# RWKV scan: two of four head pairs keep the inverse and the masked scores in the other partition half

**Profile.** How to read it: one execution, slowest core, us unless ns; L and a number is a source line. 1 busy time by engine, 2 the same in 40 slices (tenths; PEclk the granted TensorE clock), 3 DMA queues, 4 the chain that set the end, 5 groups by cost and what they waited for, 6 DMA issues and landing times. The chain is left out here.

```text
span 997.1 us, 16530 instructions; the slowest of 8 cores (977.1 to 997.1 us)
## 1 busy us (share of the span) xinstructions
PE 712.1 (71%) x6710; PEld 434.4 (44%) x6710; DVE 512.4 (51%) x1060; ACT 259.3 (26%) x598; POOL 340.4 (34%) x365
## 2 busy tenths in 40 slices
PE   5869876685999874777877886758581275666575
PEld 2257665363464343766766675656131021111111
DVE  1395877515825687455554655411517943333343
ACT  0544231213213774222332323114210111101111
POOL 0113554200010047355432542211003578846630
PEclk9879999797988976778677768757786599989998
DMA  8954666336013500000000000007923899999990
GB/s 238 319 170 129 194 205 188 108 106 227 19 40 96 200 25 0 3 3 2 3 3 3 3 2 3 2 1 268 346 125 117 271 331 319 332 323 334 326 336 30
DMA packets 38314, 143.27 MB, mean 144 GB/s; under 512 B 6424, under 2 KB 7960, under 8 KB 35296
## 3 DMA queue, kind: packets, MB, share of 16 engines
q1 hardware_dynamic: 19808, 75.11, 23.0%
q0 software_dynamic: 18432, 67.12, 20.3%
HBM read 141.95 MB, written 0.26 MB: 143 GB/s over the span
## 5 line engine op out<-in xcount | busy, mean ns | idle before, releaser
L2695 PE MATMUL ps_y<-v_rows,weighted_token_of 128*64 128x512 f32 x256 | 130.7, 648 | 102.8 <-DMA v_rows<-in_v,slot_expert 57.0
L2650 DVE SCALAR_TENSOR_TENSOR u_rows<-u_rows,h_rows 128x1024 f32<-128x1024 f32 x64 | 78.0, 1228 | 105.5 <-DMA u_rows<-in_u,slot_expert 105.3
L2695 PEld LDWEIGHTS ps_y<-v_rows,weighted_token_of 128*64 128x64 f32 x256 | 33.3, 146 | 199.6 <-issue 147.6
L1125 POOL TENSOR_TENSOR lm<-lt,rwkv_masks 128x256 f32<-128x256 f32 x85 | 58.9, 728 | 145.9 <-ACT lt L1154 145.7
L2641 POOL DMA_INDIRECT u_rows<-in_u,slot_expert x64 | 68.4, 1069 | 98.4 <-DVE slot_expert L2583 68.1
L2641 POOL DMA_INDIRECT v_rows<-in_v,slot_expert x64 | 68.0, 1062 | 40.1 <-PE ps_y L2695 30.7
L632 DVE SCALAR_TENSOR_TENSOR vM<-vM,silu_x 128x1024 f32<-128x1024 f32 x32 | 53.3, 1682 | 28.7 <-DMA vM<-in_ada_rows 28.7
L1202 PE MATMUL ps_rs<-xd,td 64*64 64x64 f32 x1088 | 51.8, 241 | 19.0 <-issue 15.4
L1166 ACT ACTIVATE xd<-ps_rs 128x256 f32<-128x256 f32 x85 | 32.7, 384 | 106.0 <-PE ps_rs L1202 79.2
L1436 DVE TENSOR_TENSOR ti<-ti,ps_rs 128x256 f32<-128x256 f32 x68 | 27.8, 409 | 62.0 <-PE ps_rs L1202 61.9
L1202 PE MATMUL ps_rs<-ti,lm 64*64 64x64 f32 x1088 | 52.9, 249 | 6.5 <-ACT kt L1159 2.0
(11 more groups left out here) (482 smaller groups left out, 1473.5 us busy)
## 6 DMA issues: line engine op xcount, KB each, us to landing
vM<-in_ada_rows SPq DMA_DIRECT2D x32, 512.0 KB, 4.4
wide_ring<-in_w_wide SPq DMA_DIRECT2D x8, 2048.0 KB, 16.3
gate_w<-in_w_wide SPq DMA_DIRECT2D x10, 1024.0 KB, 5.7
win_ring<-in_w_rw SPq DMA_DIRECT2D x14, 512.0 KB, 5.5
fX<-in_ada_w SPq DMA_DIRECT2D x2, 2048.0 KB, 14.8
x_slots<-in_x_slots SPq DMA_DIRECT2D x1, 2048.0 KB, 17.5
h_f<-in_ada_w SPq DMA_DIRECT2D x1, 2048.0 KB, 24.4
ada_row<-in_ada_rows SPq DMA_DIRECT2D x4, 512.0 KB, 20.6
```

Of the source, the lines that this page charges most:

```text
L1125: level_s[g].mark(g_.tensor_tensor(lm[g][:, n], lt[g][:], mask(1 - lanes[g][i].z, M_OFF + n, [P, PAIRS, C]), ALU.mult))
L2650: v.scalar_tensor_tensor(out=u[:, s % RU], in0=u[:, s % RU], scalar=1.0, in1=b.h2_rows[:], op0=ALU.mult, op1=ALU.mult, accum_out=dots[:, s ...
L2695: mm = pe.matmul(ps_y[k][0:TO, :], lhs[:, s // GROUP % 2, s % GROUP], vv[:, s % RV, k * (D // 2):(k + 1) * (D // 2)], start=(s == 0), stop ...
```

**Starting point.**

- median of the timed runs: 999.43 us (996.23 to 1014.99)
- profiled execution: 998.89 us, its slowest core's span 997.1 us
- busy over the span: PE 71%, PE weight load 44%, VectorE 51%, ScalarE 26%, GpSimd 34%
- scan, first to last level product: 398.3 to 664.3 us of the span
- level products at L1202 (ti, lm): 1088 instructions, 52.9 us busy
- level products at L1202 (xd, td): 1088 instructions, 51.8 us busy
- VectorE transposes of ti into td, L1439: 68 instructions, 30.3 us busy

**Task.**

```python
def step(S, inp):
    k_t, v_t, w_t, kk_t, a_t = inp[:5]
    s_kk = jnp.einsum("...vk,...k->...v", S, kk_t)
    S = S * w_t[..., None, :] - s_kk[..., :, None] * (kk_t * a_t)[..., None, :] + v_t[..., :, None] * k_t[..., None, :]
    if need_out:
        return S, jnp.einsum("...vk,...k->...v", S, inp[5])
    return S, None
S, out = lax.scan(step, S0, xs)      # 8 heads of 64, two directions, 256 context and 512 latent tokens
```

**Modification.** For pairs 0 and 1 nothing moves. For pairs 2 and 3, ti and lt (and so lm) of head h lie in partition half 1 - h, while td and xd stay in half h. The level products of these pairs then read rows of one half of the array and write columns of the other, and the heads are taken in the order pair 0, 2, 1, 3. VectorE's transpose between td and ti, which was one instruction, becomes one for pairs 0 and 1 and one per half for pairs 2 and 3, five times per chunk; ScalarE's copy to lt is split in the same way. The level sums lie in two PSUM banks instead of one, pairs 0 and 1 in the first, pairs 2 and 3 in the second, and the sums of level 32 move with them.

```diff
--- before.py
+++ after.py
@@ -699,6 +699,7 @@
 
 HALF_DECAY = 0.5 * DECAY
 LEVELS = [2, 4, 8, 16, 32]
+CROSSED = PAIRS // 2
 M_NEG1_ST, M_STRICT, M_NEG_INCL, M_INCL, M_OFF = 0, 1, 2, 3, 4
 N_MASKS = 4 + len(LEVELS)
 
@@ -1083,6 +1084,22 @@
 
             return slice(h * C + z * C // 2, h * C + (z + 1) * C // 2), slice(z * C // 2, (z + 1) * C // 2)
 
+        def side(m, h):
+
+            h = 1 - h if m >= CROSSED else h
+            return slice(h * C, (h + 1) * C)
+
+        def level_sums(g):
+
+            return psw[g][1][:, :, 0:2 * C]
+
+        def level_form(t):
+            return t[:].rearrange("p (b m) x -> p b (m x)", b=2)
+
+        def last_sums(g):
+
+            return psw[g][1][:, 1, PAIRS * C:2 * PAIRS * C].rearrange("p (m x) -> p m x", x=C)
+
         def bank(g, k, half):
             return psw[g][k][:, half, 0:PAIRS * C].rearrange("p (m x) -> p m x", m=PAIRS)
 
@@ -1151,7 +1168,10 @@
 
                     dve_s[g].wait(act, i, "bt" if lanes[g][i].out else "tt_m")
                     pe_s[g].wait(act, i, "Q")
-                    act_s[g].mark(act.activation(quad(lt[g]), wide(g, 0, KEY), ACT.Copy))
+                    act.activation(lt[g][:, 0:CROSSED], wide(g, 0, KEY)[:, 0], ACT.Copy)
+                    for h in range(2):
+                        m = act.activation(lt[g][side(CROSSED, h), CROSSED:], wide(g, 0, KEY)[side(0, h), 1], ACT.Copy)
+                    act_s[g].mark(m)
                     act_s[g].mark(act.activation(quad(qt[g]), turned_bank(g, 0), ACT.Copy, scale=-0.5))
                 for g in at_work(i):
                     pe_s[g].wait(act, i, "K")
@@ -1163,7 +1183,7 @@
                 for s in LEVELS:
                     for g in at_work(i):
                         pe_s[g].wait(act, i, f"X{s}")
-                        act_s[g].mark(act.activation(xd[g][:], bank(g, 1, 0), ACT.Copy))
+                        act_s[g].mark(act.activation(level_form(xd[g]), level_sums(g), ACT.Copy))
                 for g in at_work(i + 1):
                     values(i + 1, g)
                 in_order = i >= first_slot
@@ -1194,6 +1214,10 @@
             def across(m, h):
                 return m // 2 * 2 + h, m % 2
 
+            def level_heads():
+
+                return ((m, h) for m in (0, CROSSED, 1, CROSSED + 1) for h in range(2))
+
             def part(h):
                 return slice(h * C, (h + 1) * C)
 
@@ -1251,14 +1275,31 @@
 
                 return i >= first_slot and i + 1 < n_turns and len(at_work(i)) > 1
 
+            def level_off(g, n):
+
+                for m, h in level_heads():
+                    rows = side(m, h)
+                    mm = pe.matmul(level_sums(g)[side(0, h), m // 2, m % 2 * C:(m % 2 + 1) * C], lm[g][rows, n, m, :],
+                                   ti[g][rows, m, :], start=True, stop=True)
+                return mm
+
+            def level_on(g):
+
+                for m, h in level_heads():
+                    rows = side(0, h)
+                    mm = pe.matmul(level_sums(g)[side(m, h), m // 2, m % 2 * C:(m % 2 + 1) * C], td[g][rows, m, :],
+                                   xd[g][rows, m, :], start=True, stop=True)
+                return mm
+
             def last_off(i, g):
 
                 z = lanes[g][i].z
-                for m in range(PAIRS):
-                    for h in range(2):
-                        (p, c), (q, d) = half_of(h, z), half_of(h, 1 - z)
-                        mm = pe.matmul(psw[g][1][q, 0, m * C + c.start:m * C + c.stop], lm[g][p, last, m, d], ti[g][p, m, c],
-                                       start=True, stop=True)
+                for m, h in level_heads():
+                    (p, c), (q, d) = half_of(h, z), half_of(h, 1 - z)
+                    at = side(m, h).start + p.start % C
+                    p = slice(at, at + C // 2)
+                    mm = pe.matmul(level_sums(g)[q, m // 2, m % 2 * C + c.start:m % 2 * C + c.stop], lm[g][p, last, m, d],
+                                   ti[g][p, m, c], start=True, stop=True)
                 return mm
 
             def last_turned(i, g):
@@ -1266,8 +1307,7 @@
                 for m in range(PAIRS):
                     for h in range(2):
                         (p, c), (q, d) = half_of(h, z), half_of(h, 1 - z)
-                        mm = pe.matmul(psw[g][1][p, 1, m * C + d.start:m * C + d.stop], xd[g][q, m, c], td[g][q, m, d],
-                                       start=True, stop=True)
+                        mm = pe.matmul(last_sums(g)[p, m, d], xd[g][q, m, c], td[g][q, m, d], start=True, stop=True)
                 return mm
 
             def from_state(i, g):
@@ -1353,13 +1393,13 @@
                         act_s[g].wait(pe, i, "kt")
                     dve_s[g].wait(pe, i, f"ti{LEVELS[n - 1]}" if n else "at" if lanes[g][i].out else "mt")
                     pe.sem_inc(turn, 1)
-                    pe_s[g].mark(each_head(g, 1, 0, lm[g][:, n], ti[g]) if n < last else last_off(i, g))
+                    pe_s[g].mark(level_off(g, n) if n < last else last_off(i, g))
 
                 def on_product(n, g):
                     act_s[g].wait(pe, i, f"x{LEVELS[n]}")
                     dve_s[g].wait(pe, i, f"td{LEVELS[n - 1]}" if n else "td")
                     pe.sem_inc(turn, 1)
-                    pe_s[g].mark(each_head(g, 1, 0, td[g], xd[g]) if n < last else last_turned(i, g))
+                    pe_s[g].mark(level_on(g) if n < last else last_turned(i, g))
 
                 for n in range(last + 1):
                     for g in both:
@@ -1396,6 +1436,16 @@
             small = [P, PAIRS, C]
             four = [P, 2, 2, C]
 
+            def flat(t):
+                return t.rearrange("p m x -> p (m x)")
+
+            def crossing(to, src, to_side, src_side):
+
+                v.transpose(flat(to[:, 0:CROSSED]), flat(src[:, 0:CROSSED]))
+                for h in range(2):
+                    m = v.transpose(flat(to[to_side(h), CROSSED:]), flat(src[src_side(h), CROSSED:]))
+                return m
+
             def inverse(n, g):
                 prep_s[g].wait_last(v, n)
                 gi_s[g].mark(v.reciprocal(ginv[g][:], lanes[g][n].cur))
@@ -1418,7 +1468,7 @@
                     dve_s[g].wait(v, i, "tt_m")
                     dve_s[g].mark(v.tensor_tensor(td[g][:], tm[g][:], b.unit[:].unsqueeze(1).to_broadcast(small), ALU.add))
                     dve_s[g].wait(v, i, "td")
-                    dve_s[g].mark(v.transpose(ti[g][:].rearrange("p m x -> p (m x)"), td[g][:].rearrange("p m x -> p (m x)")))
+                    dve_s[g].mark(crossing(ti[g], td[g], lambda h: side(CROSSED, h), lambda h: side(0, h)))
                     if u.out:
                         dve_s[g].mark(v.tensor_tensor(quad(bt[g]), wide(g, 0, RHO), mask(u.z, M_NEG_INCL, four), ALU.mult))
                 for g in both:
@@ -1433,16 +1483,15 @@
                 for s in LEVELS[:-1]:
                     for g in both:
                         pe_s[g].wait(v, i, f"Y{s}")
-                        dve_s[g].mark(v.tensor_tensor(ti[g][:], ti[g][:], bank(g, 1, 0), ALU.subtract))
+                        dve_s[g].mark(v.tensor_tensor(level_form(ti[g]), level_form(ti[g]), level_sums(g), ALU.subtract))
 
                         dve_s[g].wait(v, i, f"ti{s}")
-                        dve_s[g].mark(v.transpose(td[g][:].rearrange("p m x -> p (m x)"),
-                                                  ti[g][:].rearrange("p m x -> p (m x)")))
+                        dve_s[g].mark(crossing(td[g], ti[g], lambda h: side(0, h), lambda h: side(CROSSED, h)))
                 for g in both:
                     pe_s[g].wait(v, i, f"Y{LEVELS[-1]}")
                     for h in range(2):
                         (p, _), (_, d) = half_of(h, lanes[g][i].z), half_of(h, 1 - lanes[g][i].z)
-                        dve_s[g].mark(v.tensor_tensor(td[g][p, :, d], td[g][p, :, d], bank(g, 1, 1)[p, :, d], ALU.subtract))
+                        dve_s[g].mark(v.tensor_tensor(td[g][p, :, d], td[g][p, :, d], last_sums(g)[p, :, d], ALU.subtract))
                 for g in both:
                     u = lanes[g][i]
                     if u.boundary is not None:
```

**Predicted.** TensorE and the chain of waits bound the levels about equally, VectorE after the change. Per turn +0.5 head, about 0 levels, -0.4 level 32, -0.3 half clock: -0.2 us, times 9 some -2 us; 998 us, range 985 to 1013.

**Effect.** The edit cost 1.4% of the run time.

The kernel with the change took 1013.22 us, the median of 4 runs, against 999.92 us before: a ratio of 1.0137, 95% interval 1.0091 to 1.0183. The ratio and its interval leave out the executions in which the cores of a die showed a lower granted clock and ran longer. The kernel is slower by about 13 us, clear of the noise, and just above the forecast range.

The account below looks back on a forecast made before the run.

Parts of the forecast that it names:

- Products get faster, by a quarter of a microsecond each: Scan levels: a product's 16 weights load in 0.32 us instead of 0.57, shortening a lane's chain by up to 0.5 us.
- VectorE is the limit at 2.4 to 2.7 us a level, so the levels come out even: Levels of both lanes: split transposes need 0.7 to 1.0 us more of VectorE, eating the gain at full clock.
- VectorE's 0.81 idle microseconds as room for the extra work: Levels of both lanes: VectorE's 0.81 us idle per level was set against 0.7 to 1.0 us of added transposes.
- The head of a turn, +0.5 us: Start of each turn: two first transposes add 0.7 to 1.0 us, the faster first level returns about half.
- Level 32 and half clock give back 0.4 + 0.3 us a turn: Per turn, faster products save 0.4 us in level 32 and 0.3 us in stretches with TensorE at half clock.
- The way to a slower outcome that it named: Split transposes cost 0.5 us more each, unhidden, ten per turn: 3 us a turn net, 1026 us; slower by over 2%: 0.08.

**Why the prediction was wrong.**

**The main cause.** The change is slower because VectorE became the limit of the levels at a pace slower than the old one. Between the start of one lane's transposes and the other lane's subtraction lay 0.37 us before and lie 0.98 us now, since one transpose has become three and two of them cross partition halves. A level of both lanes at its fastest went from 2.50 us, with 0.81 idle on VectorE, to 2.88 us with none; over all levels VectorE's mean idle time fell from 1.42 us to 0.68. With the transposes split in three alone, and nothing crossed, the kernel took 1014.06 us against 998.57, ratio 1.0168. With the faster products and whole transposes (the data of two pairs then being the wrong head's) it took 987.33 us, ratio 0.9874. The change as it is has 1.0137.

**Products get faster, by a quarter of a microsecond each: right.** The forecast took the scores product, whose 16 weights load in 0.32 us against the level product's 0.57, as the model. After the change a product took 0.46 us at full clock instead of 0.68, and 0.70 us instead of 1.12 at half clock. Where only one lane works, in the last turn, four levels at half clock fell from 12.50 to 10.03 us. Without the split and crossing of the transposes a level of two lanes took 2.09 us, and "about 2.0" had been forecast. The Trainium skill, "TensorEngine Tiling (Array Packing)", section Tiling Modes, says that a 64 x 64 configuration has four tiles which load weights and multiply independently. The traces agree: 1.12 us with two of them, 0.70 with four.

**VectorE is the limit at 2.4 to 2.7 us a level, so the levels come out even: the step that failed.** That VectorE becomes the limit was right for the change; the term for the transposes was too small. The forecast gave three short transposes, at 0.7 to 0.9 us, 0.35 to 0.5 us more than the whole one. (From its own figures, 0.7 to 0.9 less the whole one's 0.45, it is 0.25 to 0.45.) Before, the next lane's subtraction started 464.87 - 464.50 = 0.37 us after the start of the 0.45 us transpose. After, it starts 466.28 - 465.30 = 0.98 us after the first of the three, so the cost is 0.61 us per lane and 1.22 per level, not 0.7 to 1.0. From 2.50 to 2.88 us is +0.38 a level, +1.5 over the four levels of a turn. The levels of the eight turns with two lanes took 12.3 us more, which is 1.5 a turn.

Of the 0.61 us, splitting alone made 0.47 (0.84 us from start to start in the run with nothing crossed), within the forecast. The part that was missing is 0.14 us of overlap, lost by crossing. A short transpose lasts 0.31 us, and two that start in the same partitions began 463.97 - 463.74 = 0.23 us apart in the run with nothing crossed. Of those that cross, each began only when the one before had ended, 0.32 us apart, and so did the subtraction behind them. An estimate from these numbers: without the 0.14 us two lanes would need 2.60 us of VectorE a level, and 0.28 us less over 32 levels is about 9 us. No run shows this, as none has the faster products with transposes that are split but do not cross. The Trainium skill, "VectorE: DVE Perf Modes", section Two Vector instructions with no wait between them, gives this as a model: an instruction whose input or output starts in another group of 32 partitions than the last one's is held until all earlier Vector instructions have finished. The traces agree. In the change the three transposes took 0.94 us against 0.82; the two that cross and the subtraction behind them were held. With none crossed, the third, which moves to the upper half, and the subtraction were held too.

**VectorE's 0.81 idle microseconds as room for the extra work: not right where the products are as before.** With the transposes split alone the fastest levels took 3.01 us and VectorE idled 0.43 us in each. The products are issued in a fixed order, and through it one lane's transposes lie in the chain of both: the transposes, the other lane's subtraction, its product with lm, then the first lane's product with td. Their 0.47 us more went into the level almost whole (+0.51). So that run and the change lose nearly the same time by different ways, and that their totals agree is in part chance. In the change the same chain is shorter, about 2.7 us (an estimate: 0.46 + 0.98 + 0.49 + 0.23 us from one start to the next in the change, and 0.55 us from the second product's weight load to the subtraction in the run with whole transposes), and VectorE's own 2.88 us end last.

**The head of a turn, +0.5 us: right in size.** Two more transposes are split there. Measured +4.8 us over eight turns, 0.6 each. With the split alone the heads took 8.5 us more, 1.1 a turn, and with the faster products and whole transposes 2.1 us less, 0.3 a turn, much as the forecast's 0.7 to 1.0 us of which the first level returns about half. ScalarE's split copy, taken alone, made no measurable difference to the time (ratio 1.0022, 0.9963 to 1.0081), though its heads took 2.7 us more in the profiled execution.

**Level 32 and half clock give back 0.4 + 0.3 us a turn: wrong.** The products are faster there too, but in the turns with two lanes no return is seen. In the turn whose levels were read above, VectorE goes without a pause from level 16 into the first subtraction of level 32, so a shorter product gives nothing back there. The stretches at half clock lie in what the mean level takes above the fastest tenth, and that was 0.64 us before (3.13 less 2.49) and 0.66 after (3.53 less 2.87). The only return seen was the 1.8 us of the one turn with a single lane. Everything outside heads and levels stayed at 85.5 us against 85.6.

**With the measured terms** the sum is 8 x 1.5 + 8 x 0.6 - 1.8 = about +15 us, the profiled difference (1014.12 - 998.89 = 15.2) and near the 13 us of the medians. The forecast had -2. The way to a slower outcome that it named, ten split transposes a turn at 0.5 us with nothing to hide them and 2 us of gains, came to +3 us a turn; the measured figure is +2.1.

**The rival that fell.** The granted clock in the scan dropped from 0.72 to 0.75 down to 0.57 to 0.62, and that looked like a cause. But the split transposes alone cost as much at a clock of 0.72 to 0.75, and the run with faster products and whole transposes gained 1.3% at 0.66 to 0.70. What raises the time of a level above its fastest (stretches at half clock and stalls of TensorE) was much the same in both kernels. Over all levels with two lanes on eight cores the mean was 3.13 us before, where the fastest tenth took up to 2.49, and 3.53 after, where it took up to 2.87. So no net cost of the lower clock is to be seen there, though its share was not measured by itself. In the last turn it did eat a part of the gain: at 0.50 on every core its levels took 10.03 us, no less than the 10.02 of the kernel before at 0.84.

**What to carry to other kernels.**

Before spreading work over idle parts of one engine, count the instructions that the new layout adds on the engine that rearranges the data, and price them by the distance between starts, not by their duration. VectorE instructions that move to the other partition half lose the overlap with their neighbours: short transposes of 0.31 us began 0.23 us apart within a half and 0.32 us apart when crossing. Where two lanes share an engine, compare its load for both lanes with the shortened chain: here 2.88 us against 2.09. Idle time of an engine is not always room for more work: with a fixed order of issue, one lane's operation can lie in the other lane's chain, and here 0.47 us more of it cost 0.51 us a level while VectorE idled 0.43. A turn in which one lane works alone shows what a change of the chain is worth without that limit.

**What the runs showed beyond what was expected.**

- The order in which the heads of a product are issued hardly matters here once all four quadrants have work: 0.72 us in the old order, 0.70 in the interleaved one, 1.12 with two quadrants.
- The granted clock in the scan was lower when TensorE did the same products in less busy time. Between 400 and 660 us PE was busy 196 to 205 us at 0.72 to 0.75 before, and 174 to 181 us at 0.57 to 0.62 after. Of the half-clock product of 1.12 us, the four quadrants still take it down to 0.70, about the 0.68 us that a product took before on core 2, where the granted clock averaged 0.84 in the levels of the last turn.
